# One shared tile for the activations and the compressed key/value weight of a decoder layer

## The chip, the cores and the metric

One Trainium2 chip, all 8 cores; the cores don't talk to each other. The metric is the device time in microseconds of the slowest core.

## The reference, cut to what matters

One layer, 256 tokens, model width 1024, everything float32:

```
proj = x @ w_in        # columns: MoBA q|k|v, MLA q-down, kv-down, rotary key, gates A|B
y_A  = causal attention over q, k, v (8 heads x 64)
y_B  = latent attention: c_q, c_kv normalised, raised by w_q_up and w_kv_up
mix  = (sigmoid(g_A) * (y_A @ W_A) + sigmoid(g_B) * (y_B @ W_B)) @ W_out
h    = LN1(alpha * x + mix)
r    = alpha * h + PEER(h)   # per token 8 heads x 16 experts out of 16384
x    = LN2(r + sigmoid(r @ W_g + b_g) * (p @ W_p))
```

The change concerns the first product: `c_kv | k_r = x @ w_in[:, kv-down | rotary key]`, 256 + 32 = 288 columns, contraction over 1024. PEER fetches, for every token and expert, a row of `u` and a row of `v` (1024 floats each).

## The kernel before, in words

Each core owns 32 of the 256 tokens (its tokens come first in its copy of x) and computes its output rows alone. Keys and values of all 256 tokens are computed on every core; everything else for the 32 own tokens only, in a "quartered" form: four groups of 32 columns of TensorE each take a quarter of the output columns (`quartered`, L356 to L367, matmuls at L365).

The weights pass through SBUF once. Regions a, b, c, d of each partition (L110 to L129) are reused: a holds `w_k`, `w_v` and `w_ckv`, later `w_br`, then `pwq1`, then four of the eight gather slots `uv0..7`; b holds `w_q` and `w_cq`, later `w_gate1`, `pwq0` and the other four slots; c holds `w_q_up` and `w_kv_up`, later `subk` and `w_ple_proj`; d holds `w_gate0`, `w_out` and `w_ple_gate` in turn. The transposed activations `xT` ([128, 8, 256]) have a place of their own behind the constants; every projection reads them (L352, L380, L395 and `own`, L372).

All plain loads are issued by SyncE (SP), in one written order, through `load` (L281 to L285). A tensor is cut into `PIECES` (L210) along its second dimension, each piece a transfer of 128 rows (one for each partition) with a semaphore of its own:

- L288 to L290: `xT` and `w_ckv` alternate, four pieces each. A piece of `xT` is two k-blocks, 128 rows of 2048 bytes; one of `w_ckv` is 128 rows of 2304 bytes.
- L291 and L292: `rows4` (4 rows of 8704 bytes), `consts`, `w_k` (2 pieces), `w_q`, `w_cq`, `w_v` (2), `w_kv_up`, `w_q_up`, `w_gate0`, with no wait between them.
- L294 to L308: `w_gate1` behind cq_full, `w_br` behind v_full, `w_out` behind the first gate_full, `pwq0` behind the second, `subk` behind qup_full and vm_full, `pwq1` behind the second branch_full, three pieces of `w_ple_gate` behind mix_full.

GpSimd (POOL) issues the 32 gathers of 1 MB (L321 to L337; the last two as halves). The first needs the experts of the first two routing pairs (L846), the first four slots also pq_full 1, the next four pq_full 2; from the ninth on, a gather waits until TensorE has read its slot (values_done, L325). Then it issues the rest of `w_ple_gate` and `w_ple_proj`.

TensorE (PE) runs a hand-written order: the kv-down product (L376 to L382: for each of 8 k-blocks it waits through `arrived` for the piece that holds the block, then a product for each half of the tokens), the broadcast rows (L386), `w_k` (L352), transposes, `w_q` and `w_cq` (L365), `w_v` (L352), latent keys and values (L433, L441), scores, gates, branches, `w_out`, LN1, the routing products with `pwq0`, `subk` and `pwq1`, the expert values (L550) and the last part. In the trace each float32 product is two MATMUL records, so L380 has 32. VectorE (DVE) does the norms, the rotary parts, the top-16 searches of the routing (L803 to L855) and the dot products with u (L880). ScalarE (ACT) copies out of PSUM and does the functions.

Of the kernel before, what the change touches and what calls it, by code (L numbers as in the profile page):

```python
# [21 lines left out]
P = 128  # L22
D = 1024
T = 256
NT = T // P
KD = D // P
# [10 lines left out]
Q0, K0, V0, CQ0, CKV0 = 0, W, 2 * W, 3 * W, 3 * W + QLORA  # L37
GATE0 = CKV0 + KVLORA + ROPE
CKR = KVLORA + ROPE
# [42 lines left out]
KB = 1024  # L82
# [17 lines left out]
def memory(nc):  # L100

    m = {}
    base = -(-nc.sbuf_base // 32) * 32

    def put(name, shape, off, dt=F32):
        m[name] = nc.alloc_sbuf_tensor_at(name, shape, dt, offset=base + off)
        return off + -(-int(np.prod(shape[1:])) * 4 // 32) * 32


    a, b, c, d = 0, 41 * KB, 73 * KB, 93 * KB  # L110
    o = put("w_k", [P, KD, W], a)
    o = put("w_v", [P, KD, W], o)
    o = put("w_ckv", [P, KD, CKR], o)
    assert o <= b
    put("w_br", [P, 2, KW, D], a)
    put("pwq1", [P, KD, D], a)
    o = put("w_q", [P, KD, W], b)
    o = put("w_cq", [P, KD, QLORA], o)
    assert o <= c
    put("w_gate1", [P, KD, D], b)  # L120
    put("pwq0", [P, KD, D], b)
    o = put("w_q_up", [P, KL, H * DQK], c)
    o = put("w_kv_up", [P, KK, 2 * W], o)
    assert o <= d
    o = put("subk", [P, HP, NK], c)
    put("w_ple_proj", [P, HALVES * KP, Q * HC], o)
    put("w_gate0", [P, KD, D], d)
    put("w_out", [P, KD, D], d)
    put("w_ple_gate", [P, KD, D], d)  # L129

    for s in range(SLOTS):
        half = SLOTS // 2
        put(f"uv{s}", [P, 2 * D], (b if s < half else a) + s % half * 2 * D * 4)

    o = put("consts", [P, C_COLS], d + 32 * KB)
    o = put("rows", [P, ROWS, DQ], o)
    o = put("mask", [P, T], o)
    o = put("x_own", [P, DQ], o)
    o = put("select", [P, Q, Q, TC], o)
    o = put("avg", [P, P], o)  # L140
    o = put("small", [P, 160], o)
    xt = o
    o = put("xT", [P, KD, T], o)
    put("h_rep", [P, D], xt)
    keys = o
    o = put("k", [P, NT, W], o)
    o = put("kT", [P, KW, T], o)
    o = put("v", [P, NT, W], o)
    o = put("knT", [P, KW, T], o)
    o = put("vm", [P, NT, W], o)  # L150

    r = put("pq", [P, HQ, DKH], keys)
    r = put("pqT", [P, HQ, P], r)
    r = put("sims2", [P, HQ, NK], r)
    r = put("topv", [P, HQ, TK], r)
    r = put("topi", [P, HQ, TK], r, U32)
    r = put("topf", [P, HQ, TK], r)
    r = put("cand", [P, 2, TK * TK], r)
    r = put("cand2", [P, 2, TK * TK], r)
    r = put("best", [P, 2, TK], r)  # L160
    r = put("bpos", [P, 2, TK], r, U32)
    r = put("bab", [P, 2, 2, TK], r, U32)
    r = put("babf", [P, 2, 2, TK], r)
    r = put("eq", [P, 2, 2 * TK, TK], r)
    r = put("key", [P, 2, 2, TK], r)
    r = put("expert", [P, 2 * TK], r, U32)
    r = put("expert_last", [P, LATE], r)
    r = put("half_row", [P, 2, LATE], r, U32)
    r = put("ex", [P, 2, TK], r)
    r = put("gates", [P, 2 * TK], r)  # L170
    r = put("act", [P, GATHERS], r)
    r = put("act_gelu", [P, GATHERS], r)
    r = put("w_diag", [P, WE, TC], r)
    assert r <= o
    o = put("ckv", [P, NT, CKR], o)
    o = put("ckvT", [P, KK, T], o)
    o = put("krT", [P, T], o)
    o = put("q", [P, P], o)
    o = put("cq", [P, P], o)
    o = put("cqT", [P, P], o)  # L180
    o = put("qz", [P, 2, P], o)
    o = put("qm", [P, 2 * DQK], o)
    o = put("qnz", [P, 2, P], o)
    o = put("qrT", [P, 2, P], o)
    o = put("rope_tmp", [P, 2, P], o)
    pr = o
    put("rows4", [Q, R_SEL + P], pr)
    o = put("probs", [P, 4, T], o)
    o = put("probsT", [P, 4, NT, P], o)

    t = put("rT", [P, KQ, P], pr)
    t = put("r", [P, DQ], t)
    t = put("ple", [P, DQ], t)
    t = put("squared", [P, DQ], t)
    t = put("z2", [P, DQ], t)
    t = put("y_out", [P, DQ], t)
    assert t <= o
    o = put("y", [P, 2, P], o)
    o = put("yT", [P, 2, P], o)
    o = put("sig", [P, 2, DQ], o)  # L200
    o = put("mergedT", [P, KQ, P], o)
    o = put("z", [P, DQ], o)
    o = put("h", [P, DQ], o)
    o = put("hT", [P, KQ, P], o)
    assert base + o <= nc.sbuf_usable_end, (base + o, nc.sbuf_usable_end)
    return m

PIECES = {"xT": 4, "w_ckv": 4, "rows4": 1, "consts": 1, "w_k": 2, "w_q": 1, "w_v": 2, "w_cq": 1, "w_kv_up": 1, "w_q_up": 1,  # L210
          "w_gate0": 1, "w_gate1": 1, "w_br": 2, "w_out": 4, "subk": 1, "pwq0": 4, "pwq1": 4, "w_ple_gate": KD,
          "w_ple_proj": HALVES * KP}

# [26 lines left out]

def program(nc, io):
    m = memory(nc)
    ident = m["consts"][:, C_ID:C_ID + P]
    tok = m["consts"][:, C_TOK:C_TOK + TC]
# [12 lines left out]
    with ExitStack() as ctx:  # L257
        ps = [ctx.enter_context(nc.psum_tensor(f"bank{b}", [P, 512], F32)) for b in range(8)]
        s = {n: ctx.enter_context(nc.semaphore(n)) for n in SIGNALS}
        loaded = {n: [ctx.enter_context(nc.semaphore(f"{n}_piece{i}_in")) for i in range(count)] for n, count in PIECES.items()}  # L260
        v_in = [ctx.enter_context(nc.semaphore(f"late_v{i}_in")) for i in range(LATE)]
# [11 lines left out]
        def arrived(eng, name, k=0):  # L273

            steps = m[name].shape[1] // PIECES[name]
            if k % steps == 0:
                eng.wait_ge(loaded[name][k // steps], 16)

        @block.sync
        def _(sp):  # L280
            def load(name, pieces=None):  # L281
                steps = m[name].shape[1] // PIECES[name]
                for i in range(PIECES[name]) if pieces is None else pieces:
                    k = slice(i * steps, (i + 1) * steps)
                    sp.dma_start(m[name][:, k], io[name][:, k]).then_inc(loaded[name][i], 16)  # L285


            for i in range(PIECES["xT"]):  # L288
                load("xT", [i])
                load("w_ckv", [i])  # L290
            for name in ("rows4", "consts", "w_k", "w_q", "w_cq", "w_v", "w_kv_up", "w_q_up", "w_gate0"):  # L291
                load(name)  # L292

            sp.wait_ge(s["cq_full"], 1)  # L294
            load("w_gate1")
            sp.wait_ge(s["v_full"], 1)
            load("w_br")
            sp.wait_ge(s["gate_full"], 1)
            load("w_out")
            sp.wait_ge(s["gate_full"], 2)  # L300
            load("pwq0")
            sp.wait_ge(s["qup_full"], 1)
            sp.wait_ge(s["vm_full"], NT)
            load("subk")
            sp.wait_ge(s["branch_full"], 2)
            load("pwq1")
            sp.wait_ge(s["mix_full"], 1)
            load("w_ple_gate", range(PLE_EARLY))  # L308

            sp.wait_ge(s["out_ready"], 1)  # L310
            sp.dma_start(io["out"], m["y_out"][:]).then_inc(s["out_written"], 16)
            sp.wait_ge(s["out_written"], 16)
# [32 lines left out]
        def _(pe):  # L345
# [26 lines left out]
            own = lambda k: m["xT"][:, k, 0:TC]  # L372
# [1 line left out]


            for k in range(KD):  # L376
                arrived(pe, "xT", k)
                arrived(pe, "w_ckv", k)
                for n in range(NT):
                    last = nc.tensor.matmul(ps[n][:, 0:CKR], m["xT"][:, k, n * P:(n + 1) * P], m["w_ckv"][:, k, :],  # L380
                                            start=(k == 0), stop=(k == KD - 1))
# [11 lines left out]
            for k in range(KD):  # L393
                c, i = divmod(k, KQ)
# [186 lines left out]
        def _(act):  # L581
# [81 lines left out]
            for e, (pq, turned, _) in enumerate(ROUTE_BANKS):  # L663
                two = slice(2 * e, 2 * e + 2)
                act.wait_ge(s["pq_full"], e + 1)
                copy(m["pq"][:, two, :].rearrange("p i d -> p (i d)"), ps[pq][:, 0:2 * DKH]).then_inc(s["pq_ready"], 1)
                act.wait_ge(s["pqT_full"], e + 1)
                copy(m["pqT"][:, two, :].rearrange("p i d -> p (i d)"), ps[turned][:, 0:2 * P]).then_inc(s["pqT_ready"], 1)
                act.wait_ge(s["hrep_full"], 2 * e + 2)
                copy(m["h_rep"][:, e * 512:(e + 1) * 512], ps[(2, 7)[e]][:, :]).then_inc(s["hrep_ready"], 1)  # L670
# [244 lines left out]
def token_order(core):  # L915

    return np.roll(np.arange(T), -core * TC)
# [82 lines left out]
```

## Time and profile before

| | us |
|---|---|
| median of 3 runs | 248.38 (248.19 to 250.07) |
| the profiled execution, device time | 247.96 |
| its span, slowest core (core 5) | 245.9 |
| spans of the 8 cores | 244.4 to 245.9 |
| busy TensorE / VectorE / ScalarE / GpSimd in the span | 143.8 / 81.8 / 41.2 / 44.7 |
| moved from HBM | 78.88 MB, 321 GB/s over the span |

The span is the time from the first to the last instruction of a core; the device time holds some 2 us more around it. All times in the rows below are us from the start of the core's span, on core 5 where no other core is named. "SPq" is the queue on which SyncE issues transfers. A DMA share of 1.00 means that the core's 16 DMA engines had a packet in hand all the time.

### The profile page before, as it was taken

The numbers are of one execution on the slowest core, as the hardware profiler recorded it, in microseconds if no ns is written. First come the engines' busy times: TensorE is split into PE (matmuls) and PEld (weight loads), VectorE is DVE, ScalarE is ACT, GpSimd is POOL, SyncE is SP. The second block draws the span as 40 slices with busy tenths as digits, with TensorE's granted clock in tenths as the row PEclk, the third lists the DMA queues.
The fourth block names the chain that finished last, engine by engine and source line by source line (L and its number), as shares of the span: only waits on it lengthen the run. The fifth ranks groups of instructions, "written<-read, shape, count | busy, mean of one in ns | idle before, by whom it ended". The sixth has DMA issues, their size and how long they took to land.

```text
span 245.9 us, 3043 instructions; the slowest of 8 cores (244.4 to 245.9 us)
## 1 busy us (share of the span) xinstructions
PE 143.8 (58%) x1253; PEld 64.9 (26%) x1253; DVE 81.8 (33%) x250; ACT 41.2 (17%) x111; POOL 44.7 (18%) x47
## 2 busy tenths in 40 slices
PE   0999999999969474665342008622332333344873
PEld 0763448446536131323121001000000000000332
DVE  1003013000321010204801989544444444446104
ACT  2032024004072320102012031000000000000312
POOL 0000000000000000000074006743443334780000
PEclk9997999999999979599955555555555555555587
DMA  6999999999999999999999998999999999999980
GB/s 167 266 339 360 328 335 350 358 347 336 333 327 329 347 347 341 348 339 351 317 371 311 337 351 239 319 325 343 339 340 343 351 344 339 339 348 326 323 264 25
DMA packets 11429, 78.88 MB, mean 321 GB/s; under 512 B 1300, under 2 KB 1428, under 8 KB 4372
## 3 DMA queue, kind: packets, MB, share of 16 engines
q1 hardware_dynamic: 5480, 41.47, 50.3%
q0 software_dynamic: 5936, 37.23, 45.0%
q8 instruction: 10, 0.16, 0.3%
q14 instruction: 3, 0.02, 0.1%
HBM read 78.56 MB, written 0.13 MB: 320 GB/s over the span
## 4 chain that ended last, share of the span: by engine, by line
DMA 43%; PE 31%; DVE 9%; another core or an unknown queue 5%; POOL 4%; issue 3%; SPq 1%; ACT 1%; POOLq 1%; ACTq 0%
DMA uv<-uv_dram,expert 20%; DMA subk<-subk_dram 13%; PE bank L352 12%; DMA w_ple_proj<-w_ple_proj_dram 9%; PE bank L365 5%; PE bank L380 4%; POOL uv L317 2%; DMA w_ckv<-w_ckv_dram 2%; PE bank L550 2%; PE bank L386 1%; PE bank L433 1%; PE bank L441 1%; PE bank L370 1%; SPq L285 1%
## 5 line engine op out<-in xcount | busy, mean ns | idle before, releaser
L550 PE MATMUL bank<-uv,w_diag 128*32 128x256 f32 x256 | 34.6, 633 | 64.6 <-DVE w_diag L872 64.6
L317 POOL DMA_INDIRECT uv<-uv_dram,expert x30 | 33.2, 1106 | 171.3 <-DVE expert L846 122.3
L880 DVE SCALAR_TENSOR_TENSOR uv<-uv,h_rep 128x1024 f32<-128x1024 f32 x32 | 39.1, 1224 | 37.2 <-DMA uv<-uv_dram,expert 36.0
L550 PEld LDWEIGHTS bank<-uv,w_diag 128*32 128x32 f32 x256 | 6.5, 140 | 92.7 <-DVE w_diag L872 92.7
L679 ACT ACTIVATE act_gelu<-act 128x1 f32<-128x1 f32 x32 | 6.5, 203 | 75.4 <-DVE uv L880 75.4
L352 PE MATMUL bank<-w_k,xT 128*128 128x512 f32 x32 | 15.7, 654 | 0.0
L365 PE MATMUL bank<-pwq,hT 128*32 128x256 f32 x128 | 10.4, 460 | 8.6 <-DMA pwq<-pwq_dram 8.6
L352 PE MATMUL bank<-w_v,xT 128*128 128x512 f32 x32 | 13.9, 592 | 0.0
L380 PE MATMUL bank<-w_ckv,xT 128*128 128x288 f32 x32 | 10.1, 484 | 5.9 <-DMA w_ckv<-w_ckv_dram 5.9
L872 DVE TENSOR_SCALAR w_diag<-consts,act_gelu,gates 128x32 f32<-128x32 f32 x32 | 9.5, 297 | 0.1
L380 PEld LDWEIGHTS bank<-w_ckv,xT 128*128 128x128 f32 x32 | 7.3, 233 | 8.2 <-issue 5.9
L803 DVE MAX8 topv<-bank 128x8 f32<-128x128 f32 x4 | 1.0, 290 | 24.1 <-remote 12.1
L352 PEld LDWEIGHTS bank<-w_k,xT 128*128 128x128 f32 x32 | 6.6, 208 | 9.0 <-issue 9.0
L352 PEld LDWEIGHTS bank<-w_v,xT 128*128 128x128 f32 x32 | 6.0, 190 | 7.2 <-issue 7.2
L365 PEld LDWEIGHTS bank<-pwq,hT 128*32 128x32 f32 x128 | 4.0, 128 | 14.7 <-DMA pwq<-pwq_dram 11.4
L365 PE MATMUL bank<-w_br,yT 128*32 128x256 f32 x64 | 5.9, 505 | 3.4 <-DMA w_br<-w_br_dram 3.1
L365 PE MATMUL bank<-w_gate,xT 128*32 128x256 f32 x128 | 7.3, 380 | 0.0
L317 POOL DMA_INDIRECT uv<-uv_dram,half_row x4 | 6.5, 1613 | 3.9 <-PE bank L550 3.4
L365 PE MATMUL bank<-w_ple_gate,rT 128*32 128x256 f32 x64 | 6.0, 526 | 1.5 <-DMA w_ple_gate<-w_ple_gate_dram 1.1
L365 PE MATMUL bank<-w_out,mergedT 128*32 128x256 f32 x64 | 4.1, 384 | 3.7 <-DMA w_out<-w_out_dram 3.3
L749 DVE RECIPROCAL small<-small 128x1 f32<-128x1 f32 x1 | 0.2, 166 | 17.1 <-ACT small L632 17.1
L233 DVE TENSOR_TENSOR rope_tmp<-k,consts 128x128 f32<-128x128 f32 x2 | 0.6, 292 | 13.2 <-ACT k L583 13.1
(210 smaller groups left out, 158.4 us busy)
## 6 DMA issues: line engine op xcount, KB each, us to landing
w_gate<-w_gate_dram SPq DMA_DIRECT2D x2, 4096.0 KB, 38.7
pwq<-pwq_dram SPq DMA_DIRECT2D x8, 1024.0 KB, 28.3
w_br<-w_br_dram SPq DMA_DIRECT2D x2, 2048.0 KB, 26.4
w_out<-w_out_dram SPq DMA_DIRECT2D x4, 1024.0 KB, 23.5
w_ple_gate<-w_ple_gate_dram POOLq DMA_DIRECT2D x5, 512.0 KB, 17.8
w_k<-w_k_dram SPq DMA_DIRECT2D x2, 1024.0 KB, 11.9
w_q<-w_q_dram SPq DMA_DIRECT2D x1, 2048.0 KB, 17.5
w_cq<-w_cq_dram SPq DMA_DIRECT2D x1, 2048.0 KB, 22.4
```

The lines of the kernel that those rows point to most:

```text
L285: sp.dma_start(m[name][:, k], io[name][:, k]).then_inc(loaded[name][i], 16)
L317: pool.indirect_dma_start(out=dst, out_offset=None, in_=table, in_offset=bass.IndirectOffsetOnAxis(ap=index, axis=0)).then_inc(arrived, 16)
L352: last = nc.tensor.matmul(ps[bank + n][:, 0:cols], m["xT"][:, k, n * P:(n + 1) * P], m[name][:, k, :], start=(k == 0), stop=(k == KD - 1))
L365: last = nc.tensor.matmul(tile(bank, c, at, at + cols), stationary(k), w[:, k, c * cols:(c + 1) * cols], start=(first and k == 0), stop=(k ...
L370: return nc.tensor.transpose(ps[bank][0:width, at:at + P], x, ident)
L380: last = nc.tensor.matmul(ps[n][:, 0:CKR], m["xT"][:, k, n * P:(n + 1) * P], m["w_ckv"][:, k, :], start=(k == 0), stop=(k == KD - 1))
L386: nc.tensor.matmul(ps[4 + i][:, :], m["rows4"][:, R_SEL:R_SEL + P], m["rows4"][:, i * 512:(i + 1) * 512], start=True, stop=True).then_inc( ...
L433: last = nc.tensor.matmul(ps[c // 2][:, c % 2 * T:(c % 2 + 1) * T], m["w_kv_up"][:, k, c * P:(c + 1) * P], m["ckvT"][:, k, :], start=(k == ...
L550: last = nc.tensor.matmul(tile(7, c, 0, DQ), m["w_diag"][:, g % WE, :], m[f"uv{g % SLOTS}"][:, D + c * DQ:D + (c + 1) * DQ], start=(g == 0 ...
L679: nc.scalar.activation(m["act_gelu"][:, g:g + 1], m["act"][:, g:g + 1], ACT.Gelu).then_inc(s["gelu_ready"], 1)
L872: nc.vector.tensor_scalar(m["w_diag"][:, g % WE, :], tok, m["act_gelu"][:, g:g + 1], m["gates"][:, g:g + 1], ALU.mult, ALU.mult).then_inc( ...
L880: nc.vector.scalar_tensor_tensor(out=u, in0=u, scalar=1.0, in1=m["h_rep"][:], op0=ALU.mult, op1=ALU.mult, accum_out=m["act"][:, g:g + 1]). ...
```

## The change

`xT` and `w_ckv` become two views of one tile `head` of [128, 8, 256 + 288]: for each partition and k-block, 256 activations and then 288 weights. The host lays the two out side by side in one input, so that a row of DRAM (one partition) is 17,408 bytes. `head` is loaded as two pieces of four k-blocks, 128 rows of 8704 bytes each, in place of four pieces of `xT` and four of `w_ckv`. TensorE waits once before k-block 0 and once before k-block 4. In SBUF, region a shrinks from 41 KB to 32 KB, b, c and d move down by 9 KB, and `head` takes the place of `xT`, 9 KB longer. The products, their order and all other transfers are the same. The bytes loaded are the same.

```diff
-    a, b, c, d = 0, 41 * KB, 73 * KB, 93 * KB
+    a, b, c, d = 0, 32 * KB, 64 * KB, 84 * KB
     o = put("w_k", [P, KD, W], a)
     o = put("w_v", [P, KD, W], o)
-    o = put("w_ckv", [P, KD, CKR], o)
@@
-    o = put("xT", [P, KD, T], o)
+    o = put("head", [P, KD, T + CKR], o)
     put("h_rep", [P, D], xt)
@@
+    m["xT"] = m["head"][:, :, 0:T]
+    m["w_ckv"] = m["head"][:, :, T:T + CKR]
     return m
@@
-PIECES = {"xT": 4, "w_ckv": 4, "rows4": 1, "consts": 1, ...
+PIECES = {"head": 2, "rows4": 1, "consts": 1, ...
@@
-            for i in range(PIECES["xT"]):
-                load("xT", [i])
-                load("w_ckv", [i])
-            for name in ("rows4", "consts", "w_k", "w_q", "w_cq", "w_v", "w_kv_up", "w_q_up", "w_gate0"):
+            for name in ("head", "rows4", "consts", "w_k", "w_q", "w_cq", "w_v", "w_kv_up", "w_q_up", "w_gate0"):
                 load(name)
@@
             for k in range(KD):
-                arrived(pe, "xT", k)
-                arrived(pe, "w_ckv", k)
+                arrived(pe, "head", k)
                 for n in range(NT):
                     last = nc.tensor.matmul(ps[n][:, 0:CKR], m["xT"][:, k, n * P:(n + 1) * P], m["w_ckv"][:, k, :],
@@
-        "w_ckv": tall(w_in[:, CKV0:CKV0 + CKR]),
@@
-        own = {"xT": tall(x[token_order(core)].T),
+        own = {"head": np.concatenate([tall(x[token_order(core)].T), tall(w_in[:, CKV0:CKV0 + CKR])], axis=2),
```

## Rows read from the trace of the kernel before

**Rows 1.** The page's 40 slices of the span: DMA share in tenths, and GB/s.

```profile
DMA  6999999999999999999999998999999999999980
GB/s 167 266 339 360 328 335 350 358 347 336 333 327 329 347 347 341 348 339 351 317 371 311 337 351 239 319 325 343 339 340 343 351 344 339 339 348 326 323 264 25
```

**Rows 2.** Chain in order of time, core 5: start, us, what ended it.

```profile
1.18 4.58 DMA w_ckv<-w_ckv_dram
5.76 0.14 issue
5.90 10.07 PE bank L380 x32
...
77.79 0.33 SPq L285
...
80.79 32.11 DMA subk<-subk_dram
```

**Rows 3.** Windows of core 5: us, busy of PE, PEld, DVE, ACT, POOL, PEclk, DMA share, GB/s.

```profile
2.00:11.00 9.00, 5.10 (x13) 3.78 (x14) 0.03 (x1) 0.03 (x1) 0.00 (x0) 1.00 0.96 251
12.00:14.00 2.00, 2.00 (x10) 1.58 (x9) 0.00 (x0) 0.00 (x0) 0.00 (x0) 1.00 1.01 304
14.00:20.00 6.00, 6.00 (x18) 2.89 (x17) 0.56 (x2) 3.90 (x10) 0.00 (x0) 1.00 1.02 357
80.00:120.00 40.00, 22.34 (x254) 10.46 (x246) 9.05 (x38) 6.28 (x13) 0.00 (x0) 0.87 0.99 344
148.00:154.00 6.00, 4.92 (x40) 0.80 (x32) 6.00 (x13) 0.81 (x4) 4.16 (x4) 0.50 0.80 232
```

**Rows 4.** The same windows on core 0.

```profile
2.00:8.00 6.00, 0.00 (x0) 0.03 (x1) 0.03 (x1) 0.03 (x1) 0.00 (x0) 1.00 0.87 204
8.00:11.00 3.00, 3.00 (x6) 2.16 (x7) 0.00 (x0) 0.00 (x0) 0.00 (x0) 1.00 1.01 344
```

**Rows 5.** DMA packets, core 5: of 12 to 14 us, then of 30 to 40 us.

```profile
DMA packets 139, 0.61 MB, mean 304 GB/s; under 512 B 15, under 2 KB 15, under 8 KB 83
```

```profile
DMA packets 436, 3.37 MB, mean 337 GB/s; under 512 B 51, under 2 KB 51, under 8 KB 51
```

**Rows 6.** Timeline of SP, core 5: first and last of the eight issues, and the next.

```profile
0.75 0.38 SPq L285 DMA_DIRECT2D xT<-xT_dram  x1
...
4.00 0.58 SPq L285 DMA_DIRECT2D w_ckv<-w_ckv_dram  x1
4.62 1.38 SPq L285 DMA_DIRECT2D rows<-rows_dram  x1
```

**Rows 7.** DMA issues of single pieces, core 5: KB, us from issue to landing (second, fourth).

```profile
w_ckv<-w_ckv_dram SPq DMA_DIRECT2D x1, 288.0 KB, 5.2
...
w_ckv<-w_ckv_dram SPq DMA_DIRECT2D x1, 288.0 KB, 9.5
```

**Rows 8.** Chain in order of time, core 3: the last eight of the 32.

```profile
4.00 9.80 DMA w_ckv<-w_ckv_dram
13.81 0.14 issue
13.94 2.18 PE bank L380 x8
```

**Rows 9.** Timeline of PE, core 5, 76 to 125 us: waits for transfers.

```profile
85.25 3.56 PE L365 MATMUL bank<-w_br,yT 128*32 128x256 f32 x32 [3.12 <-DMA w_br<-w_br_dram]
...
94.32 1.07 PE L365 MATMUL bank<-w_out,mergedT 128*32 128x256 f32 x16 [1.60 <-DMA w_out<-w_out_dram]
97.05 1.07 PE L365 MATMUL bank<-w_out,mergedT 128*32 128x256 f32 x16 [1.65 <-DMA w_out<-w_out_dram]
...
109.48 1.07 PE L365 MATMUL bank<-pwq,hT 128*32 128x256 f32 x16 [2.14 <-DMA pwq<-pwq_dram]
...
113.04 0.65 PE L535 MATMUL bank<-subk,pqT 128*32 128x128 f32 x16 [1.11 <-DMA subk<-subk_dram]
```

**Rows 10.** Core 4: PE's waits for w_out (us, times, longest), and its timeline row for pwq0.

```profile
PE bank L365 <- DMA w_out<-w_out_dram: 2.9, 3, 1.3
```

```profile
109.97 1.30 PE L365 MATMUL bank<-pwq,hT 128*32 128x256 f32 x16 [2.05 <-DMA pwq<-pwq_dram]
```

**Rows 11.** Chains of cores 5 and 1: the product with w_k at two clocks.

```profile
19.59 15.63 PE bank L352 x32
```

```profile
20.07 13.93 PE bank L352 x32
```

**Rows 12.** Timeline of POOL, core 5: the eighth and the ninth gather.

```profile
131.39 0.94 POOL L317 DMA_INDIRECT uv<-uv_dram,expert  x1 [0.27 <-issue]
149.03 1.85 POOL L317 DMA_INDIRECT uv<-uv_dram,expert  x1 [16.71 <-PE bank L550]
```

More of the change, by code:

```diff
@@ L205, in memory @@
     assert base + o <= nc.sbuf_usable_end, (base + o, nc.sbuf_usable_end)
+    m["xT"] = m["head"][:, :, 0:T]
+    m["w_ckv"] = m["head"][:, :, T:T + CKR]
     return m
-PIECES = {"xT": 4, "w_ckv": 4, "rows4": 1, "consts": 1, "w_k": 2, "w_q": 1, "w_v": 2, "w_cq": 1, "w_kv_up": 1, "w_q_up": 1,
+PIECES = {"head": 2, "rows4": 1, "consts": 1, "w_k": 2, "w_q": 1, "w_v": 2, "w_cq": 1, "w_kv_up": 1, "w_q_up": 1,
           "w_gate0": 1, "w_gate1": 1, "w_br": 2, "w_out": 4, "subk": 1, "pwq0": 4, "pwq1": 4, "w_ple_gate": KD,
```

## The prediction

> **What bounds the kernel now.** I read the page's slices first. The DMA row is 9 from the second slice to nearly the last, and the rate sits near 340 GB/s in most of them [rows 1]. The reader is to see two exceptions: the first two slices (167 and 266 GB/s, some 12 us), and slice 25 (239). So the transfers are the bound for almost the whole span, and TensorE, busy for 143.8 us of 245.9, isn't.
>
> The chain in order of time seems to say otherwise: its first 77 us are nearly all TensorE, from the wait for the first `w_ckv` piece on, then SP issues and a wait of 32.11 us for `subk` [rows 2]. But `subk` is 1 MB, and at 340 GB/s it needs 3 us. The other 29 are a queue of earlier transfers that SP had issued before. TensorE's chain only has to keep that queue filled, and it did: the share is 0.99 from 80 to 120 us [rows 3]. What ends last in that stretch is therefore the queue, and TensorE waits for it again and again: 3.12 us for `w_br`, 1.60 and 1.65 us for pieces of `w_out`, 2.14 us for the last piece of `pwq0`, 1.11 us for `subk` [rows 9]. From about 82 us everything follows the queue. The gathers then have it for themselves, each waiting for a slot while others are under way.
>
> A microsecond that the queue gains at its start is thus a microsecond gained at `subk`, at `pwq1`, at the first gather and at the end, as long as nothing in between goes dry.
>
> **The change part by part.**
>
> *Bytes.* Four pieces of 256 KB and four of 288 KB are 2176 KB, 2.23 MB, before and after. In rows it is 1024 of 2.0 to 2.3 KB against 256 of 8.7 KB. That such a row goes out in one packet I take from the stretch of 30 to 40 us, where only rows of 16 KB and more are under way: 3.35 MB in 435 - 51 = 384 packets of the plain queue is 8.7 KB as a mean, so rows are split at most into pieces of some 8 KB, and an 8.7 KB row is one packet or a large one and a small one [rows 5].
>
> *The head of the queue.* On core 5 the 2 KB rows fill the queue from 2 to 11 us: 9 us at 251 GB/s, 2.26 MB, with a share of 0.96 [rows 3]. The engines were busy, yet moved a quarter less than later (344 to 357 GB/s). What would the same bytes take as 8.7 KB rows? The trace has none in the first microseconds, so I bound it.
> - Best end: at the 357 GB/s of 14 to 20 us [rows 3] 2.26 MB take 6.3 us, a gain of 2.7 us.
> - Worst end: on core 0 rows of the same width run at 344 GB/s from 8 to 11 us, and at 204 from 2 to 8 us [rows 4]. There it isn't the width of the rows that makes the head slow but the start itself, and the gain would be 0. Below 0 the rate gives no reason to go: the bytes are the same and the packets fewer.
> - Value taken: the nearest row is 12 to 14 us on core 5, just behind, where 139 - 83 = 56 packets of 8 KB and more carry at least 0.46 of the 0.61 MB [rows 5]. It shows 304 GB/s [rows 3]. 2.26 MB at 304 GB/s are 7.4 us: **1.6 us gained**.
>
> The Trainium skill has a rule that speaks against this change: "DMA: Bandwidth & Descriptors" (Specifications) gives 512 B as the smallest transfer that runs at line rate, and rows of 2 KB lie well above it. By it alone the gain would be 0, as at the worst end. The same page's table for kernel authors says to coalesce small transfers and to make each at least 1 MiB; the old pieces are a quarter of that, the new ones just over it. The trace has rows for both, core 0 after 8 us for the first, core 5 for the second.
>
> *SP.* Eight issues from 0.75 to 4.58 us become two [rows 6]. `rows4` and all behind it are issued some 2.8 us earlier. That is worth nothing by itself: SP was already ahead of the queue (share 0.96 from 2 to 11 us), and the missing 4% of 9 us, 0.4 us, are part of the 1.6. If the queue ran ahead of SP, the issues would be on the path; it can't, as a new one puts 1.1 MB into it for about 0.4 us of issuing.
>
> *TensorE's first product.* Now it starts at 5.90 us, when 0.56 MB have landed [rows 2]. It will need 1.11 MB. The second `w_ckv` piece completes the same bytes today; it was issued at 2.12 and took 5.2 us [rows 7], so 7.3 us, a start 1.4 us later. The last piece was issued at 4.00 and took 9.5 us: 13.5 us, and with 1.6 us gained 11.9. Where nothing is awaited, eight records take 2.18 us, 0.27 us each [rows 8]. So: 16 records from 7.3 to 11.7, the other 16 from 11.9 to 16.3 us, against 10.07 + 5.90 = 15.97 today. TensorE is **0.3 us later** at the end of L380. `rows4` has long landed. Queued behind L380 are L386, `w_k` and the rest up to the issue of `pwq0` at 77.79 us, all 0.3 us later. The cover is the 3.12 us wait for `w_br`, which shrinks to 3.12 - 1.6 - 0.3 = 1.2 us. Without that cover (core 4 has none) the waits for `w_out`, 2.9 us, and 2.05 us for `pwq0` stand behind it [rows 10]. Gone in the sum: 0.
>
> *SBUF addresses.* The regions move by 9 KB and the products read with another stride; every later transfer has the same rows. I cost it at 0; no row shows that an address matters.
>
> *What is late next.* After the head the same queue at the same rate. On core 5 it runs thin once: the eighth gather is issued at 131.39, the ninth at 149.03 us [rows 12], and from 148 to 154 us the rate is 232 GB/s at a share of 0.80 [rows 3], 6 x (344 - 232) / 344 = 2.0 us lost. The work before it starts from `subk` and `pwq1`, so it moves with the queue.
>
> **Sum.** 245.9 - 1.6 + 0 = 244.3 us of span. The profiled execution has 247.96 - 245.9 = 2.1 us around it: 246.4 us. The median of the runs is 0.42 us above that execution: **246.8 us**, from 248.38.
>
> **The rivals.**
>
> 1. *The start is slow, not the rows.* Core 0's two rows speak for it [rows 4]; against it speaks that core 5 stays at 251 GB/s up to 11 us [rows 3], when its start is long past. At most the last 3 of 9 us then gain: 3 x (344 - 251) / 344 = 0.8 us, and on core 0 nothing; the time is 248.0 us or more, about 248.2. The page's 512 B rule would come out here.
> 2. *The gain is there but given back.* The gap at 148 us on core 5 grows by what the queue gains, if the DVE chain between `pwq1` and the ninth gather doesn't move up. For it: a gap exists there already. Against: `subk` and the last `pwq0` piece are waited for by 1.11 and 2.14 us [rows 9], so the chain follows the queue. It gives 248.4 us.
> 3. *Larger rows at once at full rate.* Gain 2.7 us: 245.7 us. Against it: 304 GB/s in 12 to 14 us.
> 4. *Slower: the late first product takes over.* All 128 rows of a transfer must be in, and if the engines drift apart, the first half lands hardly before the second, at 12 us. Then L380 ends at 12 + 32 x 0.27 = 20.7 us, 4.7 late, and if in addition one more stretch of half clock falls into a full product (the product with `w_k` took 15.63 us on core 5 and 13.93 on core 1 [rows 11], 1.7 more), TensorE is 6.4 us late. Core 4 has 2.9 + 2.05 = 5.0 us to give [rows 10]; 1.4 us come through: 249.8 us. It decides from 5 us of lateness on, a first half behind 12.3 us. Against it: the same bytes are in by 7.3 us now.
>
> That the change doesn't do what it says is hardly open: it is two views and one load.
>
> **How the numbers follow.** A median of a few runs of this kernel can tell about 1% from nothing, 2.5 us. The forecast (gain 0.9 to 2.4 us) has 0.45, rival 1 0.25, rival 2 0.06, rival 3 0.14, rival 4 0.10. Nearly all of rival 3, and a piece of the forecast, lie past 245.9: faster 0.17. Of rival 4 about half is past 250.9: slower 0.06. Same: 0.77. Range: from the best end of the unknown rate, 245.4 (rival 3 less the 0.3 us by which medians differ), to 249.0, above rivals 1 and 2 and short of rival 4's 249.8.
>
> **What would show it.** Right: two issues of `head`, about 1.1 MB each; a first L380 at 6.5 to 7.5 us; from 2 us on the window of 9 us at 290 GB/s or more on core 5; L380 ending at 15.5 to 16.8 us; the wait for `w_br` on core 5 shorter, `subk` landing near 111.3 us and the span near 244.3. Rival 1: 2 to 8 us as slow as now on core 0, and `subk` at its old 112.9. Rival 2: `subk` early, the ninth gather not. Rival 3: 340 GB/s from 2 us on. Rival 4: no wait for `w_br` or `w_out`, and idle slices in the DMA row between 60 and 120 us. The prediction is wrong if `subk` lands later than now, or if it lands early and the end doesn't follow.

## The result and the profile after

| | before | after |
|---|---|---|
| median, us, 26 runs of each | 248.45 (247.74 to 250.69) | 247.04 (246.39 to 249.03) |
| ratio of the times, with its 95% interval | | 0.9937 [0.9923, 0.9951] |
| the profiled execution, device time | 247.96 | 246.9 |
| its span, slowest core (core 5 in both) | 245.9 | 244.8 |
| mean of the spans of the 8 cores | 245.36 | 244.05 |

The change saves 1.4 us by the medians and 1.6 us by the ratio, 0.6%. This is less than the 1% by which the chances were drawn, but the interval, from many runs, lies wholly below 1. The ratios here and below leave out executions in which one half of the chip was slower at a lower clock, and they are not quotients of the two medians, from which they can differ by some 0.3%.

I read the page's slices first, as before [rows 1], then the line on packets.

```profile
DMA  6999999999999999999999999999999999999990
GB/s 182 281 327 327 335 343 347 352 337 337 337 315 341 324 348 341 343 341 348 335 351 345 320 351 317 313 319 345 341 345 345 337 343 348 348 335 313 337 270 25
DMA packets 10565, 78.88 MB, mean 322 GB/s; under 512 B 1204, under 2 KB 1332, under 8 KB 3252
```

The bytes are the same and the packets 864 fewer: 1024 rows became 256, which is 768, and the rest are 96 of a few bytes each, 16 for each of the six transfers that are gone. So an 8.7 KB row is one packet. The first two slices moved from 167 and 266 GB/s to 182 and 281, and slice 25, the gap at 148 us, from 239 to 317.

Windows of core 5, with the columns of [rows 3]:

```profile
2.00:11.00 9.00, 2.75 (x6) 2.04 (x7) 0.03 (x1) 0.03 (x1) 0.00 (x0) 1.00 0.95 267
12.00:14.00 2.00, 2.00 (x10) 1.58 (x9) 0.56 (x2) 0.00 (x0) 0.00 (x0) 1.00 1.07 321
80.00:120.00 40.00, 26.34 (x300) 12.27 (x288) 11.11 (x45) 6.95 (x15) 0.00 (x0) 0.75 1.00 342
148.00:154.00 6.00, 4.92 (x40) 0.98 (x40) 6.00 (x13) 0.81 (x4) 5.10 (x4) 0.50 0.95 318
```

The head of the queue runs at 267 GB/s, up from 251, at the same share. Its engines had a packet in hand as before and still moved far less than the 340 of later. Core 0, with [rows 4] of before:

```profile
2.00:8.00 6.00, 1.56 (x3) 1.17 (x4) 0.03 (x1) 0.03 (x1) 0.00 (x0) 1.00 0.94 283
8.00:11.00 3.00, 3.00 (x10) 2.15 (x8) 0.00 (x0) 0.00 (x0) 0.00 (x0) 1.00 0.98 288
```

From 2 to 8 us it gained 79 GB/s, and from 8 to 11 it lost 56. One core is a poor witness here, so I took the same windows on all eight cores and worked out their means: 246 GB/s before and 274 after from 2 to 11 us; in its two parts, 223 to 270 from 2 to 8 us and 291 to 280 from 8 to 11.

The eight cores also put [rows 4] in another light. Before, from 8 to 11 us, cores 0, 2, 4 and 7 ran at 344 to 369 GB/s, and cores 1, 3, 5 and 6 at 207 to 246. In each of the pairs 0 and 1, 2 and 3, 4 and 5, 6 and 7 one core was fast while the other was slow. So the 344 of core 0 isn't what narrow rows reach once the start is past: the mean of the eight there is 291. What the two cores of a pair share, no run here shows.

SP's timeline (with [rows 6]) and the chain of waits of core 5 (with [rows 2]):

```profile
0.75 0.85 SPq L286 DMA_DIRECT2D head<-head_dram  x2
1.65 0.40 SPq L286 DMA_DIRECT2D rows<-rows_dram  x1
```

```profile
0.75 7.46 DMA head<-head_dram
8.25 9.62 PE bank L377 x32
17.87 3.62 PE bank L383 x8
...
80.81 2.06 SPq L286
83.51 28.46 DMA subk<-subk_dram
```

Two issues in place of eight. The first product starts at 8.25 us, not 5.90, and ends at 17.87, not 15.97. It is L377 now, as the lines behind the loads moved up by three. `subk` lands at 83.51 + 28.46 = 111.97 us, and landed at 112.90. TensorE's timeline shows what became of the waits of [rows 9]:

```profile
83.66 2.36 PE L363 MATMUL bank<-w_br,yT 128*32 128x256 f32 x39 [0.52 <-issue]
90.34 1.93 PE L363 MATMUL bank<-w_out,mergedT 128*32 128x256 f32 x16 [1.27 <-DMA w_out<-w_out_dram]
93.78 1.94 PE L363 MATMUL bank<-w_out,mergedT 128*32 128x256 f32 x16 [1.51 <-DMA w_out<-w_out_dram]
96.36 1.93 PE L363 MATMUL bank<-w_out,mergedT 128*32 128x256 f32 x16 [0.65 <-DMA w_out<-w_out_dram]
109.11 1.07 PE L363 MATMUL bank<-pwq,hT 128*32 128x256 f32 x16 [1.04 <-DMA pwq<-pwq_dram]
112.10 0.64 PE L532 MATMUL bank<-subk,pqT 128*32 128x128 f32 x16 [0.55 <-DMA subk<-subk_dram]
```

The cover of 3.12 us in front of `w_br` is used up: what stands there now is 0.52 us in which TensorE waits for nothing that the profile shows. Behind it TensorE still waits for `w_out`, `pwq0` and `subk`, so the queue still sets the time, with less to spare.

Where does the gain come from? Means over the eight cores of a few instants of the timelines, in us:

| | before | after | difference |
|---|---|---|---|
| first product ends (L380, now L377) | 17.08 | 17.45 | +0.37 |
| last `w_out` piece is used | 96.51 | 95.71 | -0.80 |
| `subk` product starts | 112.49 | 111.29 | -1.20 |
| first gather is issued | 122.30 | 121.04 | -1.26 |
| last full gather is issued | 203.64 | 202.48 | -1.16 |
| last `w_ple_proj` product | 239.94 | 238.73 | -1.21 |
| end of the span | 245.36 | 244.05 | -1.31 |

The gain is complete at `subk`, and it is the same more than 120 us of gathers later. At the head itself I find (274 - 246) x 9 us = 0.25 MB, and at 340 GB/s that is 0.74 us. Another 0.5 us appear between 11 and 112 us.

They don't come from more bytes in each microsecond. From 11 to 60 us the mean of the cores is 344 GB/s before and 339 after, which is 0.23 MB less: by 60 us the lead in bytes is about used up. What stays is seen in the landings. A transfer reports its landing in 16 signals, which I take as one from each of the core's 16 DMA engines, and an instruction that waits for it starts behind the last: on core 5 the signals of the first `w_ckv` piece come from 4.17 to 5.76 us, and the product starts at 5.90. Means of the eight cores in the profiled executions, in us: a transfer's mean signal, its last, and the time from its first to its last.

| transfer | mean signal, before and after | last signal, before and after | first to last, before and after |
|---|---|---|---|
| last of the head | 11.55, 10.53 | 13.15, 11.64 | 2.93, 1.95 |
| second piece of `w_k` | 18.58, 18.13 | 20.36, 19.20 | 3.08, 2.10 |
| last piece of `w_out` | 94.35, 94.25 | 96.47, 95.67 | 3.86, 2.81 |
| `subk` | 109.68, 109.59 | 112.19, 111.15 | 4.44, 3.04 |

At the head the signals come 1.02 us earlier in the mean. At `subk` the mean signal is only 0.1 us earlier, less than the 0.3 us by which two executions of the changed kernel differ there (109.59, and 109.93 in experiment 9). But the last is 1.04 us earlier, although the first is later (107.75 before, 108.11 after): the 16 stand closer together. So the wide rows do two things. They move the bytes of the head faster, and that lead is mostly lost on the way to `subk`. And they leave the 16 engines less far apart, and that is nearly all of the gain at `subk`.

### The profile page after: what moved, and what is told of

Read it like the earlier page. It is cut to its first block, busy times and chain, and to the rows that moved or that the text cites. A ratio compares the mean times of both kernels' runs of the same rounds, so it can differ in the third digit from the quotient of the medians.

```text
span 244.8 us, 3033 instructions; the slowest of 8 cores (243.1 to 244.8 us)
## 1 busy us (share of the span) xinstructions
PE 146.6 (60%) x1253; PEld 66.1 (27%) x1253; DVE 82.0 (33%) x250; ACT 41.2 (17%) x111; POOL 42.4 (17%) x47
## 4 chain that ended last, share of the span: by engine, by line
DMA 43%; PE 30%; DVE 10%; another core or an unknown queue 5%; POOL 4%; issue 3%; SPq 1%; ACT 1%; POOLq 1%
DMA uv<-uv_dram,expert 20%; PE bank L350 12%; DMA subk<-subk_dram 12%; DMA w_ple_proj<-w_ple_proj_dram 8%; PE bank L363 5%; PE bank L377 4%; DMA head<-head_dram 3%; POOL uv L315 2%; PE bank L547 2%; PE bank L383 1%; SPq L286 1%; PE bank L430 1%; PE bank L438 1%; PE bank L368 1%
## 5 line engine op out<-in xcount | busy, mean ns | idle before, releaser
L315 POOL DMA_INDIRECT uv<-uv_dram,expert x30 | 31.2, 1041 | 173.2 <-DVE expert L843 121.3
L350 PE MATMUL bank<-w_k,head 128*128 128x512 f32 x32 | 15.7, 654 | 0.0
L377 PE MATMUL bank<-head 128*128 128x288 f32 x32 | 9.6, 467 | 8.2 <-DMA head<-head_dram 8.2
L350 PE MATMUL bank<-w_v,head 128*128 128x512 f32 x32 | 13.9, 592 | 0.0
L377 PEld LDWEIGHTS bank<-head 128*128 128x128 f32 x32 | 7.0, 224 | 10.4 <-DMA head<-head_dram 8.2
L363 PE MATMUL bank<-w_out,mergedT 128*32 128x256 f32 x64 | 6.9, 571 | 3.9 <-DMA w_out<-w_out_dram 3.4
L350 PEld LDWEIGHTS bank<-w_k,head 128*128 128x128 f32 x32 | 6.6, 208 | 9.0 <-issue 9.0
L350 PEld LDWEIGHTS bank<-w_v,head 128*128 128x128 f32 x32 | 6.0, 190 | 7.2 <-issue 7.2
L363 PE MATMUL bank<-w_gate,head 128*32 128x256 f32 x128 | 7.3, 380 | 0.0
L363 PEld LDWEIGHTS bank<-w_gate,head 128*32 128x32 f32 x128 | 4.1, 110 | 2.7 <-issue 0.2
```

The lines of the kernel that those rows point to most:

```text
L315: pool.indirect_dma_start(out=dst, out_offset=None, in_=table, in_offset=bass.IndirectOffsetOnAxis(ap=index, axis=0)).then_inc(arrived, 16)
L350: last = nc.tensor.matmul(ps[bank + n][:, 0:cols], m["xT"][:, k, n * P:(n + 1) * P], m[name][:, k, :], start=(k == 0), stop=(k == KD - 1))
L363: last = nc.tensor.matmul(tile(bank, c, at, at + cols), stationary(k), w[:, k, c * cols:(c + 1) * cols], start=(first and k == 0), stop=(k ...
```

## The experiments

Each was timed in five rounds beside the kernel before, on the same chip: the experiments 1 to 4 together, 5 to 8 together, and 9 to 12 together on another chip. The medians of before were 248.40 to 248.95 from one group to the next, so a ratio says more than a difference between groups. Theory A, after the result: the wider packets pay for all of it, at the head of the queue. Rivals: the SBUF places, the single tile, the number of transfers.

**1. The places alone.** Before's eight loads, with after's regions.

```diff
-    a, b, c, d = 0, 41 * KB, 73 * KB, 93 * KB
+    a, b, c, d = 0, 32 * KB, 64 * KB, 84 * KB
@@ (w_ckv moves from region a to just behind xT)
```

> The kernel before, eight transfers of 2 KB rows from two inputs, but all SBUF regions at the places of the changed kernel (w_ckv stands alone behind xT). If the gain comes from the loads, as forecast, this runs at 248.4 us, ratio 1.000 within 0.002, and moves about 251 GB/s from 2 to 11 us on core 5. If the 9 KB shift of the regions is what helps, it runs at about 246.9 us, ratio 0.994.

Measured: 0.9992 [0.9971, 1.0013], and 240 GB/s over 2 to 11 us as the mean of the cores. The places do nothing.

**2. One tile, eight transfers.** Rows of 2176 bytes.

```diff
-PIECES = {"head": 2,
+PIECES = {"head": 8,
```

> The shared tile loaded as eight transfers, one k-block each, 128 rows of 2176 bytes. If the width of the rows is the cause, nothing is gained at the head: 248.4 us, ratio 1.000, though TensorE may start L377 earlier (0.28 MB suffices). If the pitch of the DRAM rows (17 KB instead of 8 and 9 KB) or the single input is the cause, it runs at 246.9, ratio 0.994.

Measured: 0.9991 [0.9972, 1.0010], 244 GB/s. A shared tile with narrow rows gives nothing.

**3. Two transfers, narrow packets.** The input is padded by 64 bytes behind each k-block, so that a row of DRAM breaks into four packets of 2176 bytes.

```diff
-sp.dma_start(m[name][:, k], io[name][:, k])
+sp.dma_start(m[name][:, k], (io[name][:, k, 0:T + CKR] if name == "head" else io[name][:, k]))
```

> Two transfers as in the changed kernel, but the input is padded by 64 bytes behind each k-block, so that each row goes out as four packets of 2176 bytes: 1024 packets in two transfers. If the width of the packets is the cause: ratio 1.000. If it is the number of transfers (two instead of eight, each with its semaphore writes): ratio 0.994.

Measured: 0.9990 [0.9959, 1.0022], 251 GB/s. With two issues and two waits, but narrow packets, the gain is gone. So it is the packet's width, and not the number of transfers, of issues or of waits. The landings say the same. With narrow packets at the head (before, experiments 1, 2 and 3) the second `w_k` piece takes 3.05 to 3.32 us from its first signal to its last, as the mean of the cores. With rows of 8 KB and more (after, experiments 4, 6, 8 and 9) it takes 1.80 to 2.17 us; experiments 5, 7, 10 and 12 lie between, with 2.41 to 2.80.

**4. Wide rows, eight transfers.** Each transfer takes 32 neighbouring partitions; TensorE waits for 64 in place of 16.

```diff
+            for i in range(2):
+                for j in range(0, P, P // 4):
+                    sp.dma_start(m["head"][j:j + P // 4, 4 * i:4 * i + 4], io["head"][j:j + P // 4, 4 * i:4 * i + 4]
+                                 ).then_inc(loaded["head"][i], 16)
```

> Rows of 8704 bytes as in the changed kernel, but in eight transfers, each a quarter of the partitions of one half. If the width of the rows is the cause: ratio 0.994, as the changed kernel, and 265 to 285 GB/s from 2 to 11 us. If the number of transfers is the cause: ratio 1.000.

Measured: 1.0030 [1.0003, 1.0057], which neither theory had. The window of core 5:

```profile
2.00:11.00 9.00, 2.37 (x5) 1.80 (x6) 0.03 (x1) 0.03 (x1) 0.00 (x0) 1.00 1.00 221
```

The share is 1.00 and the rate 221 GB/s; the mean of the cores is 222. The engines were never without a packet, and each packet took longer. The difference from after is where the rows of one transfer come from and go: the 16 engines work at 32 neighbouring rows of DRAM and 32 neighbouring partitions at a time, and there are eight such transfers.

**5. The same, every fourth partition.** `j:P:4` in place of `j:j + P // 4`, so that each transfer is spread over all 128.

> Eight transfers with rows of 8704 bytes again, but each takes every fourth partition of one half and not a block of 32 neighbours. The block form was slower than the kernel before (1.003), with packets that took longer. If that was because 16 engines wrote into 32 neighbouring partitions, the spread form runs at 0.994, as the width of its rows says. If eight transfers cost by themselves, it is at 1.000 or above, like the block form.

Measured: 0.9976 [0.9954, 0.9998], and 258 GB/s as the mean. The spread brings back 36 of the 52 GB/s that separate experiment 4 from after. In time it brings back 0.0054 of 0.0093. So it was mainly the neighbouring rows; whether in DRAM or in SBUF, these runs don't tell, as both change together. The rest belongs to eight small transfers of two rows for each engine, or to a stride that is still not that of a whole transfer; that I can't separate. The Trainium skill, "DMA: Bandwidth & Descriptors" (The descriptor swizzle), has each engine write to a port of its own in a transfer over 128 partitions, with 32 neighbouring partitions lying on half of the ports. The 222 against 258 GB/s go that way; the ports themselves no run here shows.

**6. One transfer.** Rows of 17 KB. Rival 4 of the prediction was never near in the profile after, so this makes the first product late on purpose.

```diff
-PIECES = {"head": 2,
+PIECES = {"head": 1,
```

> The whole shared tile as one transfer of 128 rows of 17,408 bytes; TensorE's first product then waits for all 2.23 MB. Theory of the queue: the head moves its bytes no slower than in the changed kernel (265 to 285 GB/s from 2 to 11 us), L377 starts near 11.5 us and ends near 20.3, 3 us later than in the changed kernel, and that lateness is absorbed by the waits for w_br, w_out and pwq0 before subk (3.4 + 1.0 + 0.6 us on core 5 there): ratio 0.994, 246.9 us. Rival 4 (the late first product takes over): ratio 1.000 to 1.006, and no wait left for w_out or pwq0.

Measured: 1.0030 [0.9996, 1.0063], 249.79 us, with runs from 247.38 to 251.07. The head is the quickest of all, 284 GB/s as the mean, and the time is worse than after's by (1.0030 - 0.9937) x 248.4 = 2.3 us. Against the kernel before the interval still holds 1.000. The chain of core 5 has where it begins:

```profile
0.75 9.65 DMA head<-head_dram
10.44 10.92 PE bank L377 x32
21.36 4.32 PE bank L383 x8
25.68 17.29 PE bank L350 x32
```

TensorE ends the first product at 21.36 us, 3.5 later than in after. Then the product with `w_k` takes 17.29 us, where it took 15.63 in before and after. SP's timeline shows what hangs on that, on core 5 and then on core 0:

```profile
80.94 2.46 SPq L286 DMA_DIRECT2D w_out<-w_out_dram  x4
```

```profile
75.97 2.59 SPq L286 DMA_DIRECT2D w_out<-w_out_dram  x4
```

And the windows of core 5 and of core 0:

```profile
30.00:80.00 50.00, 50.00 (x345) 27.30 (x347) 5.46 (x26) 7.72 (x19) 0.00 (x0) 0.86 1.00 339
80.00:92.00 12.00, 9.45 (x190) 5.62 (x180) 2.49 (x13) 5.50 (x15) 0.00 (x0) 1.00 0.88 249
```

```profile
30.00:80.00 50.00, 48.54 (x390) 26.34 (x390) 5.96 (x29) 10.97 (x27) 0.00 (x0) 0.93 1.00 341
80.00:92.00 12.00, 10.10 (x202) 6.06 (x201) 3.34 (x14) 4.77 (x11) 0.00 (x0) 1.00 0.99 331
```

Up to 80 us both queues are full. On core 5 TensorE's granted clock was 0.86 in the mean (0.81 in long stretches, 1.00 in short ones between them), it had no idle time left, and `w_out` was issued at 80.94 us. By then the queue had run thin: 249 GB/s from 80 to 92 us, (339 - 249) x 12 / 339 = 3.2 us lost. On core 0, at 0.93, it was issued 5 us sooner and nothing was lost. The profile's spans follow: 246.7 to 247.7 us on cores 4 to 7, 242.6 to 245.2 on cores 0 to 3. In the execution profiled cores 4 to 7 were at the lower clock together, but its 249.77 us lie at the median of the runs, in all 14 of them the slowest core is one of these four, and experiment 8 shows the same order in an execution where the cores end within 3 us of each other. This is rival 4. It isn't decided by the waits ahead of `subk`, as I had it, but by whether `w_out` is issued before the queue is empty, near 80 us.

The lower clock came with the circumstances more than with the kernel. All four profiles of experiments 5 to 8 show 0.92 or 0.93 from 30 to 80 us on cores 0 to 3 and 0.86 to 0.89 on cores 4 to 7, where before and after have 1.00 on all eight. The kernel before, timed beside them, was granted 0.707 over its whole span on cores 4 to 7, and 0.722 beside experiments 1 to 4 on the same chip. So the 2.3 us belong to that lower clock. Experiment 12 has a first product that ends nearly as late, at 1.00, and loses nothing.

**7. Four transfers.** Rows of 4352 bytes.

```diff
-PIECES = {"head": 2,
+PIECES = {"head": 4,
```

> The shared tile in four transfers of two k-blocks, rows of 4352 bytes. If the gain grows with the width of the rows, this lies between the 2176-byte rows in eight transfers (0.999) and the changed kernel (0.994): 0.996 to 0.998. If 4 KB is wide enough: 0.994. If only few transfers and wide rows together help: 0.998 to 1.000.

Measured: 0.9918 [0.9894, 0.9943], 246.86 us (246.48 to 247.16). The head runs at 264 GB/s, a little below after's 274. The first product starts at 4.5 to 6.7 us and ends at 14.8 to 16.4. The chain, the issue of `w_out` and the windows of core 5:

```profile
0.75 3.70 DMA head<-head_dram
4.49 10.86 PE bank L377 x32
15.35 4.23 PE bank L383 x8
19.59 17.43 PE bank L350 x32
```

```profile
74.93 1.77 SPq L286 DMA_DIRECT2D w_out<-w_out_dram  x4
```

```profile
30.00:80.00 50.00, 47.98 (x385) 26.81 (x383) 6.87 (x33) 11.93 (x30) 0.00 (x0) 0.88 1.00 341
80.00:92.00 12.00, 10.13 (x200) 5.91 (x200) 2.64 (x9) 4.07 (x10) 0.00 (x0) 1.00 0.99 339
```

This pairs with experiment 6: TensorE is nearly as slow (0.88, `w_k` 17.43 us), but it started 6 us sooner, `w_out` is issued at 74.93, and the queue stays full.

Lateness and clock add up, and a clock that is low enough does it alone. In the profiles of experiments 2 and 3 cores 4 and 5 were at 0.81 all the way from 30 to 92 us. In experiment 3 the first product of core 5 ended at 17.63 us, no later than in after, yet `w_out` went out at 81.60 us and the queue ran thin; in experiment 2 it ended at 14.52, `w_out` went out at 78.50, and the queue stayed full. That execution of experiment 3 took 251.19 us, where its median is 248.35. Core 5, experiment 3 and then experiment 2:

```profile
80.00:92.00 12.00, 9.79 (x127) 5.16 (x123) 1.59 (x8) 5.50 (x14) 0.00 (x0) 0.81 0.87 284
```

```profile
80.00:92.00 12.00, 10.57 (x182) 6.25 (x186) 2.85 (x13) 5.41 (x14) 0.00 (x0) 0.81 0.99 331
```

So after, with its first product at 17.87 us, has no margin left at 0.81, and experiment 7 with 15.35 us may have some.

**8. Two transfers, not shared.** `xT` whole, `w_ckv` whole: rows of 8 and 9 KB, two tiles.

```diff
-PIECES = {"xT": 4, "w_ckv": 4,
+PIECES = {"xT": 1, "w_ckv": 1,
```

> No shared tile: xT and w_ckv stay apart, each loaded as one transfer with whole rows of 8192 and 9216 bytes. If the width of the rows is all there is to it, and the shared tile only a way to get there: 0.994, though TensorE's first product waits for both, 2.23 MB. If the shared tile (pitch, order of bytes) is needed: 0.998 or more.

Measured: 1.0076 [1.0051, 1.0102]. The head runs at 279 GB/s, as fast as with the shared tile. But the first product needs both tensors whole, `w_out` is issued at 75.1 to 80.3 us, latest on core 5, which is the one to lose its queue again:

```profile
80.00:92.00 12.00, 9.80 (x175) 5.74 (x171) 1.77 (x9) 5.50 (x14) 0.00 (x0) 0.81 0.94 289
```

The profiled execution took 247.86 us and the median of the runs is 250.71, so this line shows the kind of the loss and only a part of its size. The first product starts at 11.0 to 12.1 us, and the clock is the low one of experiments 5 to 8. So the wide rows need no shared tile. What the tile gives is half of both tensors in one wide transfer, and with it a first product in time.

**9. After again,** on the chip of the next three, as their measure.

> The changed kernel itself, beside the next three on one chip: ratio 0.994 to the kernel before.

Measured: 0.9940 [0.9915, 0.9966]; 272 GB/s.

**10. Four transfers, not shared.** Rows of 4096 and 4608 bytes.

```diff
-PIECES = {"xT": 4, "w_ckv": 4,
+PIECES = {"xT": 2, "w_ckv": 2,
```

> The kernel before with two pieces each for xT and w_ckv in place of four: still two tiles and two inputs, rows of 4096 and 4608 bytes, four transfers of 0.5 to 0.6 MB, and TensorE waits for the same two halves as in the changed kernel. If rows of 4 KB are all that is needed, as the four-transfer form of the shared tile (0.992) suggests: 0.992 to 0.994, and the shared tile adds nothing. If the single input matters: 0.997 or more.

Measured: 0.9963 [0.9940, 0.9985]; 261 GB/s. Better than before without any shared tile. Against experiment 7, with packets of the same width and as many transfers, it seems to fall short: 0.9963 against 0.9918. The intervals just touch, and the two ran on different chips. Against the changed kernel on the same chip, 0.9940 [0.9915, 0.9966] in experiment 9, the intervals overlap widely. So it isn't shown that the shared tile gives anything beyond its wide rows.

**11. Narrow rows later.** `w_q` and `w_cq`, 4.2 MB in the middle of the queue, in rows of 2 KB in place of 16 KB.

```diff
+                if name in ("w_q", "w_cq"):
+                    for k in range(KD):
+                        sp.dma_start(m[name][:, k:k + 1], io[name][:, k:k + 1]).then_inc(loaded[name][0], 16)
+                    return
```

> The kernel before, but w_q and w_cq (4.2 MB), which arrive in the middle of the queue, are loaded in rows of 2048 bytes (eight transfers each) and not of 16 KB; TensorE still waits for the whole of each. If narrow rows cost wherever they stand, in proportion to the 2.2 MB that gained 1.5 us: 2.8 us slower, ratio 1.011, and fewer GB/s between 15 and 30 us. Rival 1 (only the start is slow, whatever the rows): ratio 1.000 within 0.002.

Measured: 1.0047 [1.0021, 1.0073], 1.2 us more, between the two expectations. The window of core 0, before and then here:

```profile
15.00:30.00 15.00, 15.00 (x37) 7.24 (x36) 2.43 (x12) 4.15 (x10) 0.00 (x0) 0.89 1.00 339
```

```profile
15.00:30.00 15.00, 15.00 (x37) 7.11 (x36) 2.43 (x12) 4.15 (x10) 0.00 (x0) 0.89 1.00 326
```

TensorE did the same in both; the share is 1.00 in both; only the rate fell. Over the eight cores it fell from 343 to 310 GB/s, which is 33 x 15 = 0.49 MB or 1.4 us at 343, and 1.2 us of it are in the time (0.5 to 1.8 by the interval). Narrow rows cost 1.2 / 4.2 = 0.28 us for each MB here. There are also 16 transfers in place of two, but experiment 3 against experiments 1 and 2 shows nothing gained by fewer.

The engines are driven apart here too. The second `w_k` piece, ahead of the narrow rows, takes 3.3 us from its first signal to its last, and 3.1 before. The second `w_v` piece, behind them, takes 5.7 us, and 3.3 before; its mean signal comes 1.5 us later and its last 2.8. How much of that reaches the end this profile doesn't tell: it is the slowest of the 12 executions, and on cores 4 and 5, at a clock of 0.81, `w_out` went out only at 82.08 and 81.14 us. At the head the change gained (1 - 0.9937) x 248.45 = 1.57 us on 2.23 MB, 0.70 for each; 0.33 of them, 0.74 / 2.23, are in the bytes. So the width counts in both places that were tried; for the bytes themselves it counts about as much at the start, and the rest of the 0.70 isn't in the rate but, as far as the landings tell, in how far apart the engines stand.

The size by which a transfer is at full rate is set at 512 bytes by the Trainium skill, "DMA: Bandwidth & Descriptors" (Specifications). By it experiment 11 would be 1.000. The measurement decides: with eight cores streaming, rows of 2 KB weren't at full rate. The same page of the Trainium skill (Rules for kernel authors) asks for 1 MiB for each transfer; experiment 7, at half of that, lost nothing.

**12. A small first transfer.** Two transfers, cut behind k-block 1: rows of 4352 and 13,056 bytes.

```diff
+            for i, part in enumerate((slice(0, 2), slice(2, 8))):
+                sp.dma_start(m["head"][:, part], io["head"][:, part]).then_inc(loaded["head"][i], 16)
```

> The shared tile in two transfers as in the changed kernel, but cut behind k-block 1 and not in the middle: rows of 4352 and 13,056 bytes. The first product can start when 0.56 MB are in, near 5 us and not 6.6 to 8.2; its third k-block then waits for the rest, near 11 us, so it ends near 11 + 24 x 0.27 = 17.5 us. If the end of the first product doesn't matter at these clocks: 0.993. If a late first product costs: 0.996 to 1.000, between the changed kernel and the single transfer (1.003).

Measured: 0.9922 [0.9893, 0.9951]; 268 GB/s. The third k-block waits until about 12 us and the first product ends at 19.2 to 21.1 us, as late as in experiment 6 on some cores. Nothing was lost in these runs: the granted clock was 1.00 from 30 to 80 us on all eight cores, and `w_out` was issued at 72.1 to 74.0 us. At that clock such an end isn't too late.

## Why the prediction came out near

*The bound.* "From about 82 us everything follows the queue" held. The differences in the table of instants run from -1.16 to -1.31 us from `subk` on. But the step before it, that a microsecond which the queue gains at its start is a microsecond gained at `subk`, held for the number and not for the reason: the mean signal was 1.02 us earlier at the end of the head and 0.09 at `subk`, and the last signal 1.51 and 1.04. The ninth gather on core 5 came at 148.00 in place of 149.03 us, so it moved with the queue. In the mean of the cores it moved by only 0.44 us (144.62 to 144.18), but the last full gather by 1.16, so rival 2, which would take the gain back there, fell.

*The places and SP at 0.* Both held, by experiment 1, and by experiment 3, where two issues alone gave nothing.

*The rate of the head.* This is the term that was mis-sized. I chose 304 GB/s and 290 or more on core 5; it was 267, and 274 as the mean of the cores. In place of 1.6 us the head gave 16 GB/s x 9 us = 0.14 MB = 0.4 us on core 5 and 0.74 us in the mean. The row it was taken from, 12 to 14 us, was a rate of wide packets, but not of the start. The start is slow in its own right, which was the core of rival 1; where rival 1 erred is the place. It gave nothing to 2 to 8 us, and just there the mean rose from 223 to 270 GB/s.

*The queue behind the head.* I gave it nothing, and 0.5 of the 1.2 us at `subk` appear only there. These two errors nearly cancel, and that is luck: the total looks better than its terms. The rate behind the head isn't higher (344 and 339 GB/s from 11 to 60 us). A transfer has landed when the last of its 16 signals has come, and with wide rows at the head these stand closer together, 3.04 in place of 4.44 us at `subk`. The prediction spoke of engines that drift apart only in rival 4, as a danger for the first half of the wide transfers; it was the narrow rows that drove them apart, at the head and in experiment 11. Why a narrow row does that, and why the distance lasts for 100 us, stays open.

*The first product.* The start at 7.3 us was wrong for core 5, 8.25. That second half of the argument ("the second `w_ckv` piece completes the same bytes") passed over that two transfers are under way at once: on core 5, at 250 GB/s from 2 to 8 us, some 1.5 MB had moved when the first half, 1.11 MB, landed at 8.21. In the mean of the cores the start is at 7.43 us, but three cores lie at 8.2 or more. The end came at 17.87 in place of 16.3 on core 5; in the mean it moved by +0.37, and 0.3 was forecast.

*The wait for `w_br`.* Forecast 1.2 us. Gone, as TensorE was 1.9 us later on that core and not 0.3, and `w_br` came 1.2 us earlier (85.11 and 83.90 us). The waits for `w_out` behind it caught this, so that the sum still took 0 for it.

*The sum.* Span 244.3 forecast, 244.8 measured; median 246.8 forecast, 247.04 measured.

*Rival 4.* It is real, with other numbers. Experiments 6 and 8 bring it about at their lower clock, and in experiment 6 it costs 2.3 us against after. I had it decide from the waits that TensorE has to spare; it is decided at the issue of `w_out`. After, whose first product ends at 17.87 on core 5, issues `w_out` there at 70.05 us, at a clock of 1.00, some 10 ahead of the point at which the queue runs thin; at 0.81 that margin is gone, as core 5 of experiment 3 shows. Experiment 7, whose first product ends 2.5 us sooner on core 5, has the larger margin at the same clock. It is the version to take: faster than before, and no worse than after as far as the intervals tell (0.9918 [0.9894, 0.9943] against 0.9937 [0.9923, 0.9951]; these intervals overlap, so which of the two is faster stays open).

## What to carry to other kernels

Where a queue of transfers is full from start to end, two things count: the rate of its bytes, and how far apart the engines stand that carry a transfer, as it has landed only with the last of them. Wide rows helped both. Look for stretches with a share near 1.00 and a rate below the rest, and try wider rows there. But check what the merged transfer makes wait: cut it so that the first consumer can begin early, as four transfers of 4 KB rows gave nearly all of the rate and an early start. A load that an engine's progress releases has a due time of its own, the moment when the queue ahead of it is empty; margin is counted against that, not against the waits later on, and at the lowest clock that the cores are granted, not at the best.

## What I had not expected of the hardware

- Rows of 2 KB cost 0.28 us for each MB further back in the queue (343 to 310 GB/s; 339 to 326 at a share of 1.00 on core 0).
- After narrow rows at the head the 16 landing signals of a transfer stay further apart, still at `subk`, 100 us later: 4.4 us from first to last, against 3.0 after wide ones.
- The first microseconds are slow with every row tried: 223 GB/s from 2 to 8 us before, 270 after, 309 at most (experiment 6), against 340 later.
- 32 neighbouring rows and partitions at a time: 222 GB/s. Every fourth instead: 258.
- A granted clock of 0.81 can last for tens of microseconds: from 30 to 92 us on core 5 of experiments 2 and 3, and in turn with 1.00 in experiments 6 and 7, whose means over 50 us are 0.86 and 0.88. There the product with `w_k` takes 17.3 and 17.4 us, where it took 15.63.
